# First stage of a transformer and state-space layer: input projection with channels on partitions

### Which function is being tuned?

```python
xn = rmsnorm(h, p['norm_mix_g'])
proj = (xn @ p['w_in']).astype(f32)                      # 2048 x 3848
z, xbc, dt_raw, u5, gate_b, gate_c, hv, upool = split_cols(proj, IN_SPLIT_SIZES)
xbc_full = jnp.concatenate([conv_prev.astype(f32), xbc], axis=1)
xbc_c = jax.nn.silu(causal_dwconv(xbc_full, p['ssd_conv_w']) + p['ssd_conv_b'])   # 4 taps
xs, bm, cm = split_cols(xbc_c, (SSD_WIDTH, SSD_GROUPS * SSD_STATE, SSD_GROUPS * SSD_STATE))
dt = jax.nn.softplus(dt_raw + p['ssd_dt_bias'])
y_ssd, ssd_new = ssd_scan(xs, dt, a, bm, cm, ssd_h0)     # a decaying sum over all earlier tokens
y_s5, s5_re, s5_im = s5_mixer(u5, s5_re0, s5_im0, p)     # a complex diagonal recurrence over u5
y_sc = gate_b * causal_dwconv(sc_full, p['sc_conv_w'])
y_pool, pool_new = pool_mixer(upool, pool_prev, start_pos, p)
h = h + mix @ p['w_out']                                 # then cross-attention and the MLP
```

### What does the change do?

The weights of u5, x, B, C and dt become the stationary operand, in tiles of 128 channels (dt: 8 channels, high and low part side by side as 16), and all 528 tokens (448 past, 80 own rows) stream past each as two halves of 264. u5 still goes contraction step by contraction step, four tiles in eight banks; then B, C and four tiles of x follow, each one weight unit of all 16 steps. C is computed for the own rows only. Results have channels on partitions, so the convolution is taps along the free axis on VectorE, with the tap weights as scalars of each partition; it is scaled there by the tokens' root mean square, which two matmuls with the identity bring to all partitions. u5, B and x are then turned back to tokens on partitions by transposes for the state sums. The state work, and the SSD of the own rows, is placed between contraction steps of the tiles and of the own blocks. GpSimd takes every second low half of the own blocks instead of four of them. The memory's squares, the loads of small parameters and the buffers are moved to match. The diff, cut to its core:

```diff
 def own_by_pool(g):
 
-    return 3 < g < 16 and g % 3 == 1
+    return g % 2 == 1
...
+            def wide_tile(a, b, w_hi, w_lo, x_hi, x_lo, first, last):
+
+                u, w = slice(0, XH), slice(XH, XW)
+                mm(ps[:, a, 0:XH], w_hi, x_hi[:, u], first, False, True)
+                mm(ps[:, b, 0:XH], w_hi, x_hi[:, w], first, False, True)
+                mm(ps[:, a, 0:XH], w_hi, x_lo[:, u], False, False, True)
+                mm(ps[:, b, 0:XH], w_hi, x_lo[:, w], False, False, True)
+                mm(ps[:, a, 0:XH], w_lo, x_hi[:, u], False, last, True)
+                return mm(ps[:, b, 0:XH], w_lo, x_hi[:, w], False, last, True)
...
+            def tile_block(ct, between):
+
+                n, (a, b) = U_TILE + ct, TILE_BANK[ct]
+                pe.wait_ge(*((s.u5_ev, 4), (s.win_ev, 2), (s.dt_ev, 2), (s.tile_ev, 1), (s.tile_ev, 3), (s.tile_ev, 4))[ct])
+                if ct == 2:
+                    pe.wait_ge(s.dt_ask, 1)
                 for k in range(KT):
                     for stage, *args in between[k] if k in between else ():
                         stage(*args)
-                    g = 8 * b + k // 2
-                    if k % 2 == 0:
+                    g = 2 * n + k // 8
+                    if k % 8 == 0:
                         pe.wait_ge(s.lo_p, g + 1)
-                    if b == 0:
-                        pe.wait_ge(s.x_rdy, 4 * (k // 2) + 4)
-                    sl, w, _ = half(g // 2, g % 2)
-                    lo = ring_l[sl][:, w][:, n * (k % 2):n * (k % 2) + n]
-                    hi = hi_in[g % HB_IN][:, n * (k % 2):n * (k % 2) + n]
-                    for t in range(5):
-                        idx = 5 * b + t
-                        bank = PROJ_BANK[idx]
-                        if k == 0 and idx >= 8:
-                            pe.wait_ge(s.proj_ev, idx - 7)
-                        if t == NT:
-                            i = three(ps[0:OB, bank, 0:n], xo_h[:, k, :], xo_l[:, k, :], hi, lo, k == 0, k == KT - 1)
-                            if k % 2 == 1:
-                                i.then_inc(s.used, 1)
-                        else:
-                            m, c = (W if b == 0 else WO, BD if b == 1 else n)
-                            x = slice(WO * t, WO * t + m)
-                            i = three(ps[0:m, bank, 0:c], xp_h[k // 2][:, k % 2, x], xp_l[:, k, x], hi[:, 0:c], lo[:, 0:c],
-                                      k == 0, k == KT - 1)
-                            if k == KT - 1:
-                                i.then_inc(s.proj_done, 1)
-
-            def own_block(j):
+                    w_hi = hi_in[g % HB_IN][:, P * (k % 8):P * (k % 8) + P]
+                    w_lo = ring_l[SLOT[n]][:, P * k:P * k + P]
+                    if ct == 1:
+                        i = three(ps[:, a, 0:OB], w_hi, w_lo, x_h[k // 2][:, k % 2, PAST:XW], x_l[:, k, PAST:XW], k == 0, k == KT - 1)
+                    else:
+                        i = wide_tile(a, b, w_hi, w_lo, x_h[k // 2][:, k % 2, :], x_l[:, k, :], k == 0, k == KT - 1)
+                    if k % 8 == 7:
+                        i.then_inc(s.used, 1)
...
+            for k in range(KT):
+                g = k // 2
+                if k % 2 == 0:
+                    pe.wait_ge(s.lo_p, g + 1)
+                    pe.wait_ge(s.x_rdy, k + 2)
+                sl, w = half(g // 2, g % 2)
+                for c in range(4):
+                    v = slice(512 * (k % 2) + P * c, 512 * (k % 2) + P * c + P)
+                    i = wide_tile(2 * c, 2 * c + 1, hi_in[g % HB_IN][:, v], ring_l[sl][:, w][:, v],
+                                  x_h[k // 2][:, k % 2, :], x_l[:, k, :], k == 0, k == KT - 1)
+                    if k == KT - 1 and c < 3:
+                        i.then_inc(s.u5_done, 1)
+                if k % 2 == 1:
+                    i.then_inc(s.used, 1)
+
+            pe.wait_ge(s.dtw_rdy, 2)
+            pe.wait_ge(s.u5_ev, 2)
+            for k in range(KT):
+                for part, x in enumerate((x_h[k // 2][:, k % 2, :], x_l[:, k, :])):
+                    for j in range(2):
+                        i = mm(ps[0:2 * NH, j, 0:XH], dt_w[:, k, :], x[:, XH * j:XH * j + XH], k == 0 and part == 0,
+                               k == KT - 1 and part == 1, True)
+            i.then_inc(s.dt_done, 1)
+            row_sums()
...
+            tile_block(0, {1: [(rows_turned,)], 3: [(dt_rows,)], 5: [(turn_windows, 0), (turn_windows, 1)],
+                           10: [(turn_windows, 2), (turn_windows, 3)], 15: [(turn_own,)]})
+            tile_block(1, {})
+            tile_block(2, {2: [(turn_powers, g) for g in range(4)], 3: [(turn_powers, g) for g in range(4, 8)], 6: [(s5_state, 0)],
+                           10: [(decay_sums,)]})
+            tile_block(3, {2: [(turn_back, 0)], 6: [(s5_state, 1)]})
+            tile_block(4, {2: [(turn_back, 1)], 4: [(s5_state, 2)]})
+            tile_block(5, {0: [(s5_state, 3)], 6: [(turn_back, 2)], 12: [(s5_inputs, 0)]})
+            own_block(0, {0: [(s5_inputs, 1)], 4: [(s5_inputs, 2), (turn_back, 3)], 8: [(s5_inputs, 3)], 15: [(turn_back, 4)]})
+            own_block(1, {2: [(decay_rows,)], 8: [(past_states,)]})
+            own_block(2, {0: [(own_states,)]})
+            own_block(3, {2: [(own_rows,)], 10: [(s5_outputs,)]})
+            own_block(4, {6: [(turn_gelu,)], 14: [(glu,)]})
...
-            for d in range(4):
-                pe.wait_ge(s.wx_rdy, d + 1)
-                lhsT = cst[0:OB + 3, K_SH + R * d:K_SH + R * d + R]
-                mm(ps[0:R, 5, :], lhsT, wx[0:OB + 3, d, 0:GW], d == 0, d == 3)
-                mm(ps[0:R, 2, 0:256], lhsT, wx[0:OB + 3, d, GW:768], d == 0, d == 3).then_inc(s.wx_used, 1)
-
-            def conv(t):
-                b0, b1 = CV_BANK[t % 2]
-                if t == 1:
-                    pe.wait_ge(s.cvo_ev, 2)
-                if t >= 2:
-                    pe.wait_ge(s.cv_ev, 2 * t - 2)
-                for d in range(4):
-                    pe.wait_ge(s.wx_rdy, 4 * t + d + 5)
-                    lhsT = idn[0:WO, d:d + W]
-                    mm(ps[0:W, b0, :], lhsT, wx[0:WO, d, 0:GW], d == 0, d == 3)
...
+            def tap(out, x, ct, d, sm=None):
+
+                if d == 0:
+                    ts(out, x, cvp[:, ct, 0:1], cvp[:, ct, 4:5], ALU.mult, ALU.add)
+                else:
+                    stt(out, x, cvp[:, ct, d:d + 1], out, ALU.mult, ALU.add, sm)
+
+            def conv(ct):
+
+                a, b = TILE_BANK[ct]
+                v.wait_ge(*unit_used(U_TILE + ct))
+                own = 0 if ct == 1 else PAST - XH
+                if ct != 1:
+                    tt(raw[:, 0:XH], ps[:, a, 0:XH], rsb[:, 0:XH], ALU.mult)
+                    tt(raw[:, XH:PAST], ps[:, b, 0:own], rsb[:, XH:PAST], ALU.mult)
+                tt(raw[:, PAST + 6:PAST + 6 + OWN], ps[:, b, own:own + OWN], rsb[:, PAST:PAST + OWN], ALU.mult)
+                tt(raw[:, PAST + 3:PAST + 6], ps[:, b, own + OB - 3:own + OB], rsb[:, XW - 3:XW], ALU.mult)
+                tt(raw[:, RAW - 1:RAW], ps[:, b, own + OWN:own + R], rsb[:, PAST + OWN:PAST + R], ALU.mult, s.tile_ev)
+                cp(raw[:, RAW - 4:RAW - 1], stc[:, ct, :])
+                cp(xbo[:, ct, :], raw[:, RAW - 7:RAW])
+                if ct:
+                    v.wait_ge(*((s.dt_done, 2), (s.back_done, 1), (s.silu_rdy, 5), (s.back_done, 2), (s.back_done, 3))[ct - 1])
+                o = cvo[ct % 2]
+                for d in range(4):
+                    if ct != 1:
+                        tap(o[:, 0:PAST], raw[:, d:PAST + d], ct, d)
+                    tap(o[:, PAST:PAST + OWN + 4], raw[:, PAST + 6 - d:RAW - d], ct, d, s.conv_rdy if d == 3 else None)
...
-            for t in range(NT):
-                for d in range(4):
-                    pool.wait_ge(s.wx_used, n - 3)
-                    step(pool.tensor_tensor(wx[0:WO, n % 4, 0:GW], xp[:, t, :], cvw[0:WO, 3 - d, 0:GW], ALU.mult))
-                    step(pool.tensor_tensor(wx[0:WO, n % 4, GW:640], bcp[:, t, 0:P], cvw[0:WO, 3 - d, GW:640],
-                                            ALU.mult), s.wx_rdy)
-                    n += 1
...
+            rotation(0)
+            v.wait_ge(s.sums_done, 1)
+            cp(dsum[0:W, 0:32], ps[0:W, 5, P:P + 32])
+            cp(dsum[0:R, 32:40], ps[0:R, 5, P + 32:P + 40])
+            cp(dsum[:, 40:56], ps[:, 5, P + 40:P + 56])
+            tt(dsum[0:OWN, 56:64], dsum[0:OWN, 40:48], dsum[0:OWN, 32:40], ALU.subtract, s.sums_ask)
+            rotation(1)
+            v.wait_ge(s.sums_exp, 4)
+            tt(wdt[0:W], dtm[0:W, 0:NT, :], dex[0:W, 0:32].rearrange("p (a b) -> p a b", a=NT), ALU.mult)
+            v.wait_ge(s.s5b_in, 32)
+            state(0)
+            conv(2)
+            state(1)
+            v.wait_ge(s.sq_done, 2)
+            conv(3)
+            turned_x(1)
+            state(2)
+            conv(4)
+            state(3)
+            turned_x(2)
+            lo_own_to(0)
```

(113 more changed lines are left out.)

825 lines of the change are left out of this document (404 added, 421 removed).

### Where does the old version spend its time?

One profiled execution on the slowest core, in us unless ns is written; L12 is line 12 of the kernel. 1 busy time (PEld: TensorE's weight loads), 2 busy tenths in 40 slices (PEclk: granted clock), 3 DMA queues, 4 the chain that ended last, 5 costly groups with the idle time before them and its releaser, 6 DMA issues.

```text
span 1105.2 us, 11789 instructions; the slowest of 8 cores (1077.5 to 1105.2 us)
## 1 busy us (share of the span) xinstructions
PE 985.9 (89%) x4360; PEld 628.1 (57%) x4360; DVE 835.8 (76%) x846; ACT 609.6 (55%) x697; POOL 447.2 (40%) x210
## 2 busy tenths in 40 slices
PE   4999999778888788887989898899999999999996
PEld 3779877444544344545876554455555545555553
DVE  5974277797857969969447889786978879988676
ACT  7461410444435556746426576666675757777673
POOL 4342320246550663413113443633535445555343
PEclk9995799979988998988898899999999999999998
DMA  9522231644567876968418999999999999999993
GB/s 272 186 83 95 98 112 39 262 158 167 190 237 267 284 257 216 351 240 304 160 70 301 364 335 344 313 312 314 358 326 327 330 316 330 341 344 339 339 390 119
DMA packets 41921, 281.62 MB, mean 255 GB/s; under 512 B 5177, under 2 KB 6233, under 8 KB 9463
## 3 DMA queue, kind: packets, MB, share of 16 engines
q1 hardware_dynamic: 38904, 265.13, 69.0%
q0 software_dynamic: 2288, 12.25, 3.2%
q10 hardware_dynamic: 672, 3.49, 1.1%
HBM read 279.03 MB, written 1.82 MB: 254 GB/s over the span
## 4 chain that ended last, share of the span: by engine, by line
PE 38%; DVE 18%; issue 5%; ACT 4%; POOL 3%; DMA 3%; ACTq 0%; DVEq 0%; POOLq 0%
PE ps L953 38%; DVE ring_l L1721 13%; ACT hi_tail L705 3%; DMA ring<-in_w 3%; POOL ring_l L676 3%; DVE mem_t L1402 1%; DVE h L1402 1%; PE ps L1231 0%; DVE ta_l L1402 0%; POOL gwx L651 0%; DVE h L1411 0%; DVE tg L1402 0%; ACT nat L705 0%; DVE m_ssd L1402 0%; DVE mix_h L1414 0%
## 5 line engine op out<-in xcount | busy, mean ns | idle before, releaser
L705 ACT ACTIVATE hi_tail<-ring 128x1024 fp32r<-128x1024 f32 x416 | 432.1, 1057 | 220.7 <-PE ps L953 195.2
L1721 DVE TENSOR_TENSOR ring_l<-ring,hi_tail 128x1024 fp32r<-128x1024 f32 x308 | 489.3, 1632 | 83.3 <-ACT hi_tail L705 81.7
L676 POOL TENSOR_TENSOR ring_l<-ring,hi_tail 128x1024 fp32r<-128x1024 f32 x108 | 314.2, 2912 | 417.8 <-ACT hi_tail L705 417.8
L953 PE MATMUL ps<-hi_tail,ta_h 128*65 128x512 f32 x320 | 129.4, 404 | 12.4 <-POOL ring_l L676 7.1
L953 PE MATMUL ps<-hi_tail,ta_l 128*65 128x512 f32 x320 | 127.6, 399 | 0.0
L953 PE MATMUL ps<-ring_l,ta_h 128*65 128x512 f32 x320 | 127.3, 398 | 0.0
L953 PE MATMUL ps<-hi_tail,hid_h 128*65 128x512 f32 x256 | 101.4, 396 | 5.7 <-POOL ring_l L676 2.8
L705 ACT ACTIVATE hi_in<-ring 128x1024 fp32r<-128x1024 f32 (+1 forms) x38 | 36.9, 970 | 122.4 <-PE ps L953 114.3
L953 PE MATMUL ps<-ring_l,hid_h 128*65 128x512 f32 x256 | 100.6, 393 | 0.0
L953 PE MATMUL ps<-hi_tail,hid_l 128*65 128x512 f32 x256 | 100.6, 393 | 0.0
L603 POOL TENSOR_TENSOR ring_l<-ring,hi_in 128x1024 fp32r<-128x1024 f32 (+1 forms) x24 | 56.5, 2357 | 101.2 <-ACT hi_in L705 101.2
(11 more groups left out here) (349 smaller groups left out, 1560.2 us busy)
## 6 DMA issues: line engine op xcount, KB each, us to landing
ring<-in_w SPq DMA_DIRECT2D x235, 1024.0 KB, 8.2
ring<-in_w_mem SPq DMA_DIRECT2D x4, 1024.0 KB, 7.2
xp_t<-in_xp_t SPq DMA_DIRECT2D x8, 460.0 KB, 10.5
ring<-in_w_bc SPq DMA_DIRECT2D x4, 528.0 KB, 3.9
xn<-in_mem_n ACTq DMA_DIRECT2D x2, 1024.0 KB, 7.6
mem_t<-in_mem_t POOLq DMA_DIRECT2D x1, 2048.0 KB, 8.7
ring<-in_cache_kt SPq DMA_DIRECT2D x2, 1024.0 KB, 6.6
ring<-in_mem_n SPq DMA_DIRECT2D x2, 1024.0 KB, 8.0
```

The lines of the kernel that those rows point to most:

```text
L676: pool.tensor_tensor(ring_l[sl][:, w], ring[sl][:, w], hi_tail[i % HB_TAIL][:].bitcast(F32), ALU.subtract).then_inc(s.lo_p, 1)
L705: act.activation(out, in_, func, **kw).then_inc(sm, 1)
L953: return pe.matmul(bank_ap, lhsT, rhs, start=start, stop=stop, skip_group_check=share)
L1721: v.tensor_tensor(ring_l[sl][:, w], ring[sl][:, w], hi_tail[i % HB_TAIL][:].bitcast(F32), ALU.subtract).then_inc(s.lo_v, 1)
```

### How long did it take before?

| what | value |
|---|---|
| median of 3 runs | 1118.35 us |
| profiled execution: own time, span of the slowest core | 1107.0 us, 1105.2 us |
| spans of the eight cores | 1077.5 to 1105.2 us |
| busy: TensorE, VectorE, ScalarE, GpSimd | 89%, 76%, 55%, 40% |
| moved by DMA | 281.62 MB, mean 255 GB/s |
| first matmul of the output projection (mix_h) | 350.0 us |
| matmuls of the convolution (wx), all forms, to 390 us | 16.6 + 6.1 + 5.0 + 2.4 us busy, x80 |
| split of 460 shared token columns (xp_l), VectorE | 1112 ns, x16 |
| split of 80 own columns (xo_l), VectorE | 555 ns, x16 |
| bias and scaling of the windows (xc), VectorE | 2.8 + 1.2 + 4.0 us |
| waits of TensorE for VectorE's low halves (ring_l L1565), to 390 us | 18.3 us, 12 times |

### What was expected?

TensorE and VectorE were both taken to bound the part up to the first output projection, so the gain had to be found on both. That start moves from 350.0 to about 305 us, 755 us behind stay: 1073 us, range 1045 to 1108.

### What happened to the run time?

New time over old: 0.9863, so faster.

The changed kernel takes 1100.06 us (median of 4 runs, 1094.82 to 1104.55). The ratio to the kernel before is 0.9863, with a 95% interval of 0.982 to 0.9907. On the 1118.35 us of before that is 15 us less; 1073 us was predicted, so 45 us less. (The ratio leaves disturbed runs out, which a plain median of the kernel before doesn't.) In the profiled execution the spans of the eight cores go from 1080.5 to 1092.9 us; before they went from 1077.5 to 1105.2 us.

The account below looks back on a forecast made before the run.

Parts of the forecast that it names:

- the price of a matmul: TensorE, shared stage at full clock: a matmul of 264 columns comes every 0.12 us, one of 512 every 0.23 us.
- the part behind: Everything behind the start of the first output projection: its 755 us stay as they are.
- 35 to 45: TensorE up to the first output projection: matmuls, clock, convolution and transposes together bring 35 to 45 us.
- 18 us of matmuls: TensorE, contraction steps of the shared stage: 135 us before, 117 us afterwards, 18 us less.
- 29 us of the convolution: TensorE: the convolution's matmuls, 29 us busy, go away.
- some 5 us of transposes: TensorE: about 45 new transposes of some 0.12 us each are added.
- half of the lower clock's 20 us goes: TensorE, shared stage: the lower clock adds some 20 us before; half of it was expected to go.
- VectorE's sum falls only a little: VectorE: gains the convolution, 28 us; loses low halves, 24 us, bias and scaling, 8 us, and short splits, 9 us.
- 28 us for the convolution: VectorE: six tiles of some 5 us, estimated from the 1.1 us of a 460-column operation.
- gives 16 halves to GpSimd, minus 24 us: VectorE: hands 16 of 36 low halves of own weights to GpSimd, 1.49 us each, 24 us.
- the work moves forward to where VectorE was half idle: VectorE: its work shifts to an earlier stretch where it was 26 us busy of 58.
- the strongest way to the other side: Tiles wait for VectorE's convolution and state reductions: six 12 us stalls, 1145 us; slower by over 2% had 0.11.

### Why the time came out at 1100 us: direction right, size a third

**The main cause of the measured 15 us.** In the kernel before, some cores run the block of B, dt and C, with matmuls of 136 columns, at half clock: two of eight cores at 0.57 to 0.60 between 75 and 130 us in one profile, four of eight in the next, with TensorE busy for 54 of the 55 us. They reach the output projection at 343 to 350 us, the unhindered cores at 323 to 336 us, and the time is that of the slowest core. The changed kernel streams 264 tokens in place of 136 columns, its cores have 0.88 to 0.94 there, and all come within 332.8 and 336.4 us. What tells the hindered cores from the others is a short wait: in all six, TensorE waited 0.95 to 1.93 us for ScalarE at the start of the block, and in the ten others 0.16 us or not at all. Behind the wait the clock fell and stayed at half for 44 to 48 us, until the narrow matmuls were over. Last core: 350.0 to 336.4 us. Mean core: 334.3 to 335.0 us, nothing, because the six unhindered cores (329.9 us before) come 5 us later. That the half clock costs the slowest core its time, and that wider matmuls end it, is shown on the kernel before: with nothing but that block's matmuls widened from 136 to 264 columns, four cores still waited so, but one alone fell to half clock, for 3.4 us, the last core came at 341.8 us, and the kernel took 0.9939 of its time, 7 us less. That is about half of the 15 us. That the changed kernel owes its earlier last core to the same is an inference from its trace, as no run gave it narrow matmuls, and the other half was not separated. Over the other timed runs the mean of the cores' spans also fell, by 6 to 7.5 us. How many cores of the kernel before were hindered in those runs wasn't profiled; with two of them hindered the mean span was 1090.5 us, with four 1096.9 us. That the wait starts the half clock is read from these traces; no run left the wait out.

**Right: the price of a matmul, and the part behind.** The forecast priced a matmul of 264 columns at 0.12 us, and that was met. It let the part behind the first output projection stay at 755 us: in the slowest core it was 755 us before and 757 us after. TensorE's busy time up to the first projection fell from 301.6 us (core 0 before) to 263.8 us (core 5 after), 38 us, where 35 to 45 had been stated. A part of that is luck: the terms as they were given (18 us of matmuls, half of the clock's 20 us, 29 us of the convolution, less some 5 us of transposes) make 52 us and not 35 to 45, and the convolution's 29 us added up lengths that overlap, with 24.6 us of TensorE's time under them. And it paid only where TensorE set the pace. With 160 of its matmuls left out of the changed kernel (19 us at full clock) the time was 1099.24 against 1099.66 us. A good part of that sum wasn't there in the typical core either. Core 7 up to its first output projection, before and then after:

```profile
0.00:322.90 322.90, 273.63 (x1400) 191.97 (x1400) 248.12 (x345) 135.03 (x187) 136.19 (x99) 0.97 0.53 173
```

```profile
0.00:334.60 334.60, 258.42 (x1636) 214.08 (x1636) 265.46 (x400) 133.75 (x174) 132.48 (x84) 0.90 0.49 156
```

The columns are the stretch, its length, the busy time of TensorE, its weight loads, VectorE, ScalarE and GpSimd, the granted clock, and the DMA share and rate. At full clock before, this core saves 15 us of TensorE's busy time and comes 12 us later.

**Wrong: "half of the lower clock's 20 us goes".** The loss was read from a stretch of core 0, the slowest, with a clock of 0.62, and taken for a property of the kernel. It belonged to some cores only. Its end goes with almost the whole measured gain, and there was no gain for the others, which came 5 us later: that the direction came out right hangs on this term alone. The clock of the seven other cores in that stretch would have shown it. Nor did the lower clock go from the changed kernel as a whole: up to the first projection core 7 had 0.97 before and 0.90 after, the slowest cores 0.89 and 0.87.

**Wrong: "VectorE's sum falls only a little", the step that failed most.** The forecast's terms were 28 us for the convolution, less 24 us for 16 low halves of own weights given to GpSimd (a low half is the subtraction that makes the low part of 1024 weight columns), less 8 us of bias and scaling, less 9 us of short splits: 13 us less in all. Up to the first projection VectorE's busy time rose from 240.7 to 268.0 us between the slowest cores of the two kernels, 27 us, and by 17 us in core 7, which is the fairer pair, as it was not hindered in either. The convolution was priced nearly right: 22.1 us for taps and at least 9.6 us for scaling and copies, against 28. Wrong was the term "gives 16 halves to GpSimd, minus 24 us". It has the wrong sign. With these 16 halves put back on VectorE alone, the kernel took 1089.29 us beside 1100.98 us, and VectorE, with 16 operations more, was busy for 260.8 us in place of 265.8. Beside GpSimd's halves VectorE's operations are stretched, by some 23 us in all for 16 halves, and each half takes 2.4 us on GpSimd where VectorE needs 1.22. So of the 27 us between the forecast of 1073 and the measured 1100 us, 11.7 are shown to be this term's. With GpSimd's 20 halves left out of the changed kernel altogether it took 1075.38 us, 24 us less. That kernel does less work, so this bounds what the halves on GpSimd cost and does not show where the remaining 15 us of the miss went. How these 24 us divide into VectorE's stretching and TensorE's waits for the halves was not taken apart.

**Wrong: "the work moves forward to where VectorE was half idle".** It did move, and filled VectorE: 90.1 us busy of 100 between 100 and 200 us, where core 0 before had 50.3. (The half idle VectorE was one of the hindered cores too: between 75 and 130 us it was busy for 27 us in core 0 and for 42 us in core 7.) VectorE, busy for 186 of the 204 us from 86 to 290 us, now is the pace of the stage. Taking 10.5 us of taps from it gave 8.9 us at the first projection and about 7 us in the time.

**Not come: the strongest way to the other side,** six stalls of TensorE of 12 us each at VectorE's convolution and state reductions. In the changed kernel TensorE's longest waits of that kind were 8.3 us once and 4.2 us once.

### What carries over to other kernels?

When the time is that of the slowest of several cores, read the clock and the stage ends of every core before a row of the slowest is priced: a gain may lie only there. Before work is moved off an engine that will be full, ask what the receiving engine does to it: here GpSimd's subtractions stretched what VectorE did beside them, so the 16 low halves given away made the kernel 11.7 us slower. And widening matmuls that TensorE runs at half clock can be worth more than the columns cost: here 192 matmuls of 264 in place of 136 columns took 0.9939 of the time.

### What did the runs show of the hardware that was not expected?

- TensorE was at the lower of its two clocks (1.2 GHz) for some 44 us (77.9 to 122.2 us in core 0 of before) without being idle: 44.30 us busy of 44.30, in a block of 136-column matmuls behind weights of 115 columns, and on two to four of eight cores, other ones in each profile. All six hindered cores had waited 0.95 to 1.93 us just before, the others 0.16 us or not at all. With 264 columns in the same block four cores had such a wait, of up to 2.36 us, and no core was below 0.97 over the stretch in the one profile of it; the one core that fell was back after 3.4 us.
- VectorE and GpSimd stretch each other: GpSimd's subtraction of 1024 columns takes 2.4 us alone and 3.2 to 3.5 us beside such work, VectorE's 1.2 us becomes 2.2 to 3.4, and 7 of 32 scans of 0.35 us took 1.86 to 2.55. Operations of VectorE with one input in PSUM kept their 0.69 us. A copy of 3 columns, with one input in SBUF, took 2.37 us in place of 0.17.
- One chip granted core 7 a clock of 0.85 to 0.86 from 400 us on, where the changed kernel had 0.90 to 0.92 up to 600 us and 0.97 to 0.99 behind it in the slowest core of two other profiles; the two programs differ in who subtracts the low halves. So a time of that chip was not set beside a time of another.
